# TensorE's instruction stream in the channel-mixing stage of a decoder block: written out in full, or as a loop of five trips

## The chip, the cores and the metric

The kernel runs on one core of one Trainium2 chip. The metric is the device time of one execution in microseconds, as a median of several runs. A profile of one execution is read beside it.

## The reference, cut to what matters

One decoder layer on 256 tokens of width 2048, all in fp32. A token-mixing part (sparse attention, retention, cross-attention, gates, output projection) is followed by the channel-mixing part, where the change is:

```python
h2 = rmsnorm(x, g_pre_ffn[l])
u = causal_dwconv(h2 @ w_up[l], conv_w[l], conv_b[l])        # w_up 2048 x 11264
u_gate, u_val = jnp.split(u, 2, axis=-1)
f = (jax.nn.gelu(u_gate, approximate=True) * u_val) @ w_down[l]   # w_down 5632 x 2048
x = x + rmsnorm(f, g_post_ffn[l])
```

## The kernel before

Every weight matrix is streamed from HBM once, in chunks of 512 KB (512 rows by 256 columns, or 128 partitions by 4 by 256). Four chunks are a quad, and there are four slots: `wraw` takes the raw chunk, ScalarE rounds it into `whi` (L461), VectorE writes the remainder `wlo = wraw - whi` (L679), and TensorE multiplies. Each fp32 product is three matmuls, high by high, high by low and low by high (L1064 to L1066 in `chunk_t`, L1077 to L1079 in `chunk_n`), each of 128 rows by 128 columns by 256. A chunk is 24 matmuls, and each has a weight load ahead of it. TensorE waits for a chunk on the semaphore `lo_done` (L1058, L1071); the SyncE queue loads the next chunk into a slot when VectorE is done with it; ScalarE refills `whi` when TensorE is done with the chunk (`pe_done`).

Most stages are loops (`Fori`) on every engine. In a loop the semaphore values depend on the loop's register, so the engine's sequencer computes them (records ALU_OP and FUSED_REGOPS) and ends each trip with a COMPARE_BRANCH. TensorE's loops before the channel mixing have bodies of two quads (192 matmuls a trip; with attention heads in between, at L1261, some 232).

The channel mixing has `STEPS` = 11 steps of 512 hidden columns. A step's up part is four quads (`up_quads`, 384 matmuls), its down part is eight chunks (`down`, 192 matmuls). The up part of step s+1 runs before the down part of step s. SyncE has one loop of 10 trips over these steps, ScalarE and VectorE one loop of 5 trips with two steps in each. TensorE's program for the same 10 steps is a Python loop, so its instructions are written out one after the other, with constants in all waits. `transpose_tiles` and the waits on the transposed tiles (`s_trl`) belong to the first quad of step 0 alone, which is ahead of the loop in either form.

Of the kernel before, what the change touches and what calls it, by code (L numbers as in the profile page):

```python
# [44 lines left out]
STEPS = FF // 512  # L45
# [17 lines left out]
Q0, G0 = {}, {}  # L63
# [62 lines left out]
def build(nc, x, mem, w_in, cmp_pe_k, cmp_w1_k, cmp_w2_k, cmp_pe_v, cmp_w1_v, cmp_w2_v, rel_bias,  # L126
# [3 lines left out]
    with ctx:  # L130
# [103 lines left out]
        def up_group(s):  # L234

            return 2 * s + G0["up0"] // 2
# [816 lines left out]
        def _(pe):  # L1053
# [15 lines left out]
            def chunk_n(q, c, b, hi_, lo_, k0, first, last):  # L1069

                pe.wait_ge(lo_done, 4 * q + (c + 1))  # L1071
                for k in range(CK):
                    for t in range(TT):
                        xh, xl = hi_(k0 + k)[:, t * P:(t + 1) * P], lo_(k0 + k)[:, t * P:(t + 1) * P]
                        wh, wl = whi[:, c, k, :], wlo[:, c, k, :]
                        o = bank(b, t)
                        T.matmul(o, xh, wh, start=first and k == 0 and t == 0, stop=False, skip_group_check=True)  # L1077
                        T.matmul(o, xh, wl, start=False, stop=False, skip_group_check=True)  # L1078
                        e = T.matmul(o, xl, wh, start=False, stop=last and k == CK - 1, skip_group_check=True)  # L1079
                e.then_inc(pe_done, 1)  # L1080
# [17 lines left out]
            def quad(chunk, q, b, before, x_, between={}, tiles_ready=None):  # L1098

                if -1 in between:  # L1100
                    between[-1]()
                bank_free(b, before)
                for c in range(4):
                    if tiles_ready is not None:

                        pe.wait_ge(tiles_ready[0], tiles_ready[1] + 2 * c + 2)
                    chunk(q, c, b, *x_, 4 * c, c == 0, c == 3)
                    if c in between:
                        between[c]()
# [7 lines left out]
            def transpose_tiles(src, n, pairs):  # L1117

                for k in pairs:
                    if k in (0, 4):  # L1120

                        pe.wait_ge(s_xn, len(NORM_PARTS) * n + k // 2 + 2)
                    if k == 5 and n == 1:

                        pe.wait_ge(s_gt, 1)
                    if k >= 6:

                        pe.wait_ge(s_trl, KT * n // 2 + k - 5)
                    for u in range(2):
                        for t in range(TT):  # L1130
                            e = T.transpose(bank(2 + k % 6, u)[:, t * P:(t + 1) * P], src[:, t, (2 * k + u) * P:(2 * k + u + 1) * P], eye[:, :])  # L1131
                    e.then_inc(s_tr, 1)
# [49 lines left out]
            with pe.Fori(0, 2) as i:  # L1182
                for j in range(2):
                    m, q = 2 * i + j, 2 * i + (Q0["nq"] + j)
# [55 lines left out]
            for m, (kind, n) in enumerate(MIX):  # L1240
                q, g = Q0["mix"] + m, G0["mix"] + n
# [18 lines left out]
            for g, ph in enumerate(("rqk", "rv")):  # L1260
                with pe.Fori(0, 2) as i:  # L1261
                    for j in range(2):
                        h, q = 2 * i + (HPG * g + j), 2 * i + (Q0[ph] + j)
# [43 lines left out]
            with pe.Fori(0, 2) as i:  # L1307
                for j in range(2):
                    r, q = 2 * i + j, 2 * i + (Q0["bg0"] + j)
# [40 lines left out]

            def up_quads(q, s):
                for n in range(4):
                    if s == 0 and n == 0:
                        transpose_tiles(M, 2, range(4))
                        quad(chunk_t, q, 0, up_group(s), H, {0: lambda: transpose_tiles(M, 2, (4, 5)),
                                                            1: lambda: transpose_tiles(M, 2, (6, 7))}, tiles_ready=(s_trl, KT))
                        continue
                    quad(chunk_t, q + n, n % 2, up_group(s) + n // 2, H)

            def down(q, s, u):  # L1360


                pe.wait_ge(s_al, s + 1)
                for g in range(8):
                    pe.wait_ge(s_dn, 8 * s + g + 1)
                    chunk_n(q + g // 4, g % 4, 2 + g % 4, *YR, 4 * u, True, True)

            up_quads(Q0["up0"], 0)
            for s in range(STEPS - 1):
                q = Q0["ffn"] + 6 * s  # L1370
                up_quads(q, s + 1)
                down(q + 4, s, s % 2)
            down(Q0["dn"], STEPS - 1, 0)


# [51 lines left out]
```

## Time and profile before

| | |
|---|---|
| median of 3 runs | 1836.57 us (1835.57 to 1837.01) |
| the profiled execution | 1836.57 us |
| its span, first to last instruction | 1834.6 us |
| TensorE matmuls, busy | 1767.9 us (96%), 14505 |
| VectorE, ScalarE busy | 1058.8 us (58%), 789.7 us (43%) |
| mean granted TensorE clock | 0.987 |

Matmuls overlap in the pipeline: one takes about 283 ns from start to modelled end, and the next starts before that. So the busy share hides small gaps, and how fast TensorE goes is read from the number of matmuls in a stretch. The ten steps that the change touches lie between 1106.4 and 1797.6 us.

### The profile page before, as it was taken

How to read it: one execution, taken by the hardware profiler on the slowest of the kernel's cores; microseconds unless marked ns; L12 is line 12 of the kernel's file. 1: busy time of each engine (PE TensorE's matmuls, PEld its weight loads, DVE VectorE, ACT ScalarE, POOL GpSimd, SP SyncE). 2: the span in 40 equal slices, each digit the busy share in tenths (PEclk: the TensorE clock that was granted, in tenths of full speed). 3: DMA queues.
4: the chain of work that ended last, by engine and by line, in shares of the span. 5: the costliest groups of instructions: out<-in, count | busy, mean ns of one | idle time of the engine just before them, and what ended most of it. 6: DMA issues, size and time to landing. Idle time of an engine off the chain costs nothing.

```text
span 1834.6 us, 36700 instructions
## 1 busy us (share of the span) xinstructions
PE 1767.9 (96%) x14505; PEld 1756.2 (96%) x14505; DVE 1058.8 (58%) x1321; ACT 789.7 (43%) x1036; POOL 41.1 (2%) x47
## 2 busy tenths in 40 slices
PE   6499999999999999999999799999999999999997
PEld 6499999899999999999999799999999999999997
DVE  5254547666566454464474566665665665665666
ACT  5243335444433434434444454444444444444443
POOL 0000100000031000000000000000000000000000
PEclk9799999999999999999999999999999999999999
DMA  8665547644565566666567456555555555556553
GB/s 248 125 191 180 157 141 238 209 120 144 165 191 150 183 183 183 195 195 183 168 196 230 153 159 184 184 184 184 183 182 185 180 183 184 182 183 183 184 184 115
DMA packets 321448, 327.99 MB, mean 179 GB/s; under 512 B 12239, under 2 KB 318528, under 8 KB 320832
## 3 DMA queue, kind: packets, MB, share of 16 engines
q1 hardware_dynamic: 321344, 326.45, 58.0%
q8 instruction: 84, 1.38, 0.3%
q14 instruction: 20, 0.16, 0.0%
HBM read 321.69 MB, written 3.67 MB: 177 GB/s over the span
## 4 chain that ended last, share of the span: by engine, by line
PE 53%; issue 41%; DMA 2%; DVE 2%; SPq 1%; ACT 0%; POOL 0%; DVEq 0%; POOLq 0%; ACTq 0%
PE bank L1064 11%; PE bank L1066 11%; PE bank L1065 11%; PE bank L1077 5%; PE bank L1079 5%; PE bank L1078 5%; DMA wraw<-in_w_in 1%; SPq L255 1%; DVE arena L970 0%; PE bank L1131 0%; PE bank L1193 0%; PE bank L1295 0%; PE bank L1274 0%; PE bank L1211 0%; DMA work<-in_g_pre_ffn 0%
## 5 line engine op out<-in xcount | busy, mean ns | idle before, releaser
L679 DVE TENSOR_TENSOR wlo<-wraw,whi 128x1024 fp32r<-128x1024 f32 x592 | 729.4, 1237 | 626.2 <-ACT whi L461 624.4
L461 ACT ACTIVATE whi<-wraw 128x1024 fp32r<-128x1024 f32 x592 | 625.4, 1059 | 918.7 <-PE bank L1066 620.9
L1064 PE MATMUL bank<-h_hi,whi 128*128 128x256 f32 x2688 | 765.8, 285 | 0.6 <-DVE h_lo L718 0.4
L1065 PE MATMUL bank<-h_lo,whi 128*128 128x256 f32 x2688 | 761.4, 283 | 0.0
L1066 PE MATMUL bank<-h_hi,wlo 128*128 128x256 f32 x2688 | 761.4, 283 | 0.0
L1064 PEld LDWEIGHTS bank<-h_hi,whi 128*128 128x128 f32 x2688 | 516.8, 192 | 2.2 <-issue 1.2
L1065 PEld LDWEIGHTS bank<-h_lo,whi 128*128 128x128 f32 x2688 | 516.7, 192 | 0.2
L1066 PEld LDWEIGHTS bank<-h_hi,wlo 128*128 128x128 f32 x2688 | 516.6, 192 | 0.0
L1077 PE MATMUL bank<-whi,r_hi 128*128 128x256 f32 x704 | 199.2, 283 | 0.0
L1078 PE MATMUL bank<-wlo,r_hi 128*128 128x256 f32 x704 | 199.2, 283 | 0.0
L1079 PE MATMUL bank<-whi,r_lo 128*128 128x256 f32 x704 | 199.2, 283 | 0.0
L1077 PEld LDWEIGHTS bank<-whi,r_hi 128*128 128x128 f32 x704 | 135.2, 192 | 0.0
L1078 PEld LDWEIGHTS bank<-wlo,r_hi 128*128 128x128 f32 x704 | 135.2, 192 | 0.0
L1079 PEld LDWEIGHTS bank<-whi,r_lo 128*128 128x128 f32 x704 | 135.2, 192 | 0.0
L1064 PE MATMUL bank<-m_hi,whi 128*128 128x256 f32 x384 | 108.7, 283 | 0.0
L1065 PE MATMUL bank<-m_lo,whi 128*128 128x256 f32 x384 | 108.7, 283 | 0.0
L1066 PE MATMUL bank<-m_hi,wlo 128*128 128x256 f32 x384 | 108.7, 283 | 0.0
L1077 PE MATMUL bank<-whi,m_hi 128*128 128x256 f32 x384 | 108.7, 283 | 0.0
L1078 PE MATMUL bank<-wlo,m_hi 128*128 128x256 f32 x384 | 108.7, 283 | 0.0
L1079 PE MATMUL bank<-whi,m_lo 128*128 128x256 f32 x384 | 108.7, 283 | 0.0
L1077 PE MATMUL bank<-whi,h_hi 128*128 128x256 f32 x320 | 92.0, 288 | 0.1
L1079 PE MATMUL bank<-whi,h_lo 128*128 128x256 f32 x320 | 90.8, 284 | 0.0
(202 smaller groups left out, 1759.9 us busy)
## 6 DMA issues: line engine op xcount, KB each, us to landing
wraw<-in_w_in SPq DMA_DIRECT2D x200, 512.0 KB, 3.6
wraw<-in_w_up SPq DMA_DIRECT2D x176, 512.0 KB, 3.7
wraw<-in_w_down SPq DMA_DIRECT2D x88, 512.0 KB, 3.4
wraw<-in_w_mem_kv SPq DMA_DIRECT2D x32, 512.0 KB, 3.4
wraw<-in_w_o SPq DMA_DIRECT2D x32, 512.0 KB, 3.4
wraw<-in_w_br_mem SPq DMA_DIRECT2D x16, 512.0 KB, 3.4
wraw<-in_w_br_nsa SPq DMA_DIRECT2D x16, 512.0 KB, 3.5
wraw<-in_w_br_ret SPq DMA_DIRECT2D x16, 512.0 KB, 3.4
```

The costliest lines, as they stand in the source:

```text
L255: sp.dma_start(wraw[:, c], src(c)).then_inc(loaded[c], 16)
L461: nc.scalar.activation(whi[:, c], wraw[:, c], ACT.Copy).then_inc(hi_done, 1)
L679: V.tensor_tensor(wlo[:, c], wraw[:, c], whi[:, c].bitcast(F32), ALU.subtract).then_inc(lo_done, 1)
L1064: T.matmul(o, wh, xh, start=first and k == 0 and t == 0, stop=False, skip_group_check=True)
L1065: T.matmul(o, wh, xl, start=False, stop=False, skip_group_check=True)
L1066: e = T.matmul(o, wl, xh, start=False, stop=last and k == CK - 1, skip_group_check=True)
L1077: T.matmul(o, xh, wh, start=first and k == 0 and t == 0, stop=False, skip_group_check=True)
L1078: T.matmul(o, xh, wl, start=False, stop=False, skip_group_check=True)
L1079: e = T.matmul(o, xl, wh, start=False, stop=last and k == CK - 1, skip_group_check=True)
```

## The change

The Python loop over ten steps becomes a `Fori` of five trips with two steps in each. The wait values that were constants (`q`, `s`) become register expressions, and the test for the first quad of step 0 asks whether `s` is a plain integer. The order of matmuls and all operands stay as they were; no other engine's program is touched.

```diff
             def up_quads(q, s):
                 for n in range(4):
-                    if s == 0 and n == 0:
+                    if isinstance(s, int) and n == 0:
                         transpose_tiles(M, 2, range(4))
...
             up_quads(Q0["up0"], 0)
-            for s in range(STEPS - 1):
-                q = Q0["ffn"] + 6 * s
-                up_quads(q, s + 1)
-                down(q + 4, s, s % 2)
+            with pe.Fori(0, (STEPS - 1) // 2) as i:
+                for u in range(2):
+                    q = 12 * i + (Q0["ffn"] + 6 * u)
+                    up_quads(q, 2 * i + (u + 1))
+                    down(q + 4, 2 * i + u, u)
             down(Q0["dn"], STEPS - 1, 0)
```

## Rows read from the trace of the kernel before

**Rows 1.** The page: span, busy time by engine, TensorE in 40 slices, granted clock.
```profile
span 1834.6 us, 36700 instructions
PE 1767.9 (96%) x14505; PEld 1756.2 (96%) x14505; DVE 1058.8 (58%) x1321; ACT 789.7 (43%) x1036; POOL 41.1 (2%) x47
...
PE   6499999999999999999999799999999999999997
...
PEclk9799999999999999999999999999999999999999
```

**Rows 2.** What TensorE's matmuls waited for: us in total, times, longest.
```profile
PE bank L1131 <- ACT sig L509: 23.3, 1, 23.3
PE bank L1131 <- DVE arena L711: 14.6, 2, 11.7
PE bank L1139 <- DMA work<-in_g_pre_ffn: 10.7, 1, 10.7
PE bank L1255 <- DVE wlo L679: 1.8, 2, 1.4
PE bank L1320 <- DVE work L881: 1.3, 3, 0.5
PE bank L1193 <- DVE arena L690: 1.1, 1, 1.1
PE bank L1273 <- DVE arena L690: 0.9, 1, 0.9
```

**Rows 3.** Windows: a looped stretch, then written-out ones.
```profile
core 0: us, PE busy (x) PEld busy (x) DVE busy (x) ACT busy (x) POOL busy (x), PEclk, DMA share, GB/s
696.40:765.50 69.10, 69.10 (x578) 69.10 (x577) 29.42 (x24) 28.31 (x31) 0.00 (x0) 1.00 0.64 197
1106.40:1175.50 69.10, 69.10 (x578) 69.10 (x577) 45.10 (x55) 33.37 (x40) 0.00 (x0) 1.00 0.60 184
1106.40:1797.60 691.20, 691.20 (x5762) 691.20 (x5761) 431.30 (x514) 312.86 (x355) 0.00 (x0) 1.00 0.59 183
```

**Rows 4.** TensorE's sequencer by line (PEldq): ns min/median/max, first and last start.
```profile
L1113 PEldq FUSED_REGOPS  x19: 41/41/46, 99.3 to 1019.3; - x19
L1113 PEldq ALU_OP  x19: 32/32/32, 122.3 to 1042.0; - x19
L1113 PEldq COMPARE_BRANCH  x19: 76/208/243, 122.4 to 1042.1; - x19
...
L1058 PEldq ALU_OP  x144: 32/32/42, 102.1 to 947.0; - x144
L1058 PEldq FUSED_REGOPS  x48: 46/46/60, 99.4 to 938.4; - x48
...
L1071 PEldq ALU_OP  x54: 32/32/36, 148.2 to 1039.1; - x54
L1071 PEldq EVENT_SEMAPHORE  x95: 51/51/51, 295.1 to 1817.8; - x95
...
L1261 PEldq COMPARE_BRANCH  x4: 76/142/211, 379.5 to 477.2; - x4
```

**Rows 5.** The same query, written-out stretch 1106.4 to 1797.6 us only.
```profile
L1058 PEldq EVENT_SEMAPHORE  x40: 51/51/51, 1106.5 to 1763.1; - x40
...
L1071 PEldq EVENT_SEMAPHORE  x80: 51/51/51, 1152.5 to 1794.8; - x80
```

**Rows 6.** The matmul that ends the last loop at L1113.
```profile
L1079 PE MATMUL bank<-whi,m_lo x384: 279/283/283, 147.7 to 1044.0; 128*128 128x256 f32 x192
```

**Rows 7.** DMA by queue over the whole span: packets, MB, share.
```profile
q8 instruction: 84, 1.38, 0.3%
q14 instruction: 20, 0.16, 0.0%
```

**Rows 8.** DMA by queue, 1106.4 to 1797.6 us.
```profile
q1 hardware_dynamic: 126733, 125.86, 58.1%
q8 instruction: 46, 0.75, 0.4%
```

**Rows 9.** DMA by queue, 348 to 380 us: first trip of the loop at L1261.
```profile
q1 hardware_dynamic: 3912, 3.89, 41.7%
q8 instruction: 2, 0.03, 0.4%
```

**Rows 10.** DMA by queue, 380 to 412 us: second trip (no instruction queue answered).
```profile
q1 hardware_dynamic: 4052, 4.02, 42.4%
```

**Rows 11.** DMA issues: KB each, median us from issue to landing.
```profile
wraw<-in_w_up SPq DMA_DIRECT2D x176, 512.0 KB, 3.7
wraw<-in_w_down SPq DMA_DIRECT2D x88, 512.0 KB, 3.4
...
arena<-in_x SPq DMA_DIRECT2D x8, 512.0 KB, 7.2
...
out_y<-arena SPq DMA_DIRECT2D x4, 256.0 KB, 2.8
...
work<-in_g_pre_mix SPq DMA_DIRECT2D x1, 8.0 KB, 6.7
```

**Rows 12.** What waited for TensorE and its feeders, 1106.4 to 1797.6 us.
```profile
ACT whi L461 <- PE bank L1066: 257.9, 160, 1.9
DVE wlo L679 <- ACT whi L461: 252.8, 188, 1.7
ACT whi L461 <- PE bank L1079: 119.9, 79, 1.9
```

**Rows 13.** Windows around one stall: the stall, the stretch after, the next.
```profile
329.60:331.40 1.80, 0.38 (x4) 0.17 (x3) 1.23 (x1) 0.99 (x2) 0.00 (x0) 1.00 1.06 362
331.40:334.80 3.40, 3.40 (x15) 3.24 (x16) 2.17 (x2) 2.20 (x3) 0.00 (x0) 0.50 1.04 320
334.80:338.20 3.40, 3.40 (x28) 3.23 (x28) 3.06 (x4) 1.53 (x3) 0.00 (x0) 1.00 0.97 299
```

## The prediction

> **What bounds the kernel now.** I read the page first: TensorE's matmuls are busy for 1767.9 of 1834.6 us [rows 1], and no other engine is above 58%. Then the waits of TensorE's matmuls [rows 2]: the long ones belong to the start and to the norm ahead of the channel mixing, and none lies in the ten steps that change. Then the windows, for the count of matmuls, since a busy TensorE can hide gaps [rows 3]. The written-out stretch has 5762 matmuls in 691.2 us, 119.96 ns for each. A looped stretch, the last three of four trips of a loop at L1113, has 578 matmuls in 69.1 us; a written-out window of the same width has 578 too. So TensorE starts a matmul every 120 ns in both forms, at a granted clock of 1.00, which is the 2.4 GHz level. In the written-out steps there is no gap that a new program could remove. Everything else follows TensorE: ScalarE and VectorE spend hundreds of microseconds waiting there [rows 12], and the data queue has a share of 0.59 [rows 3].
>
> From this follows: whatever the loop adds on TensorE, and its own work does not cover, is added in full to the time. Nothing downstream can give it back, because TensorE has no idle time in that stretch to catch up in.
>
> **The cover.** The sequencer of TensorE works ahead of the matmuls. The last branch of the loops at L1113 starts at 1042.1 us [rows 4], and the last matmul of that same loop starts at 1044.0 us [rows 6]. The sequencer was 1.9 us ahead, some 16 matmuls at 120 ns. A taken branch takes 208 ns as a median and one not taken 76 ns [rows 4]; that fits in 1.9 us, and this is why the looped window [rows 3] shows nothing of it. A pause of the sequencer costs only what is over 1.9 us.
>
> **The change, part by part.** *Removed:* no matmul, weight load or wait. The written-out program shrinks to a fifth. *Register work added:* in a step 16 chunk waits of the up part, at 32 ns each (L1058, ALU_OP), 4 quad waits at 46 ns (FUSED_REGOPS), and in the down part 8 chunk waits and 8 waits for VectorE's additions, at 32 ns each (L1071, ALU_OP) [rows 4]. That is 0.51 + 0.18 + 0.51 = 1.2 us a step, 12 us over ten steps. I cost it at nothing. What hides it is the sequencer's lead: the looped window [rows 3] carries the same ALU_OP per chunk and loses no matmul. The down part is denser, 32 + 32 ns and an EVENT_SEMAPHORE of 51 ns in each chunk of 2.88 us, or 4%; the 51 ns is there already in the written-out form, 80 times [rows 5]. If that cover were gone, the price is the 12 us.
>
> *Branches:* five, four of them taken, 0.2 us each, inside the 1.9 us by themselves.
>
> *Instruction supply:* this is the part that matters. The queue q8 moved 84 packets, 1.38 MB, so 16.4 KB a packet [rows 7], and 46 of them fall in the written-out stretch [rows 8]. In that stretch TensorE runs 2 x 5762 matmuls and weight loads and 40 + 80 EVENT_SEMAPHOREs [rows 3, 5], 11,644 instructions, 253 for each packet. So q8 carries TensorE's program, in pages of about 256 instructions, each fetched about 15 us after the one before it. In the loop at L1261 the first trip brings 2 pages [rows 9] and the second, over the same code, brings none [rows 10]. That body has some 232 matmuls, with loads 464, and 40 sequencer records: about 500 instructions, two pages. Pages that were run are thus kept for a while, at least two of them behind the current one.
>
> The new body is far larger: two steps are 1152 matmuls, with loads 2304, and some 100 waits and register operations, together 2400 instructions or 9.4 pages of 256. No loop in this trace goes back further than two pages. Whether a page 9.4 pages back is still there the trace doesn't show. If it is there, the back edge costs nothing. If it isn't, the sequencer has to ask for the page and wait for it at each of the four taken back edges, and it can't ask earlier, since up to the branch it reads ahead in the old direction. I take it that it isn't there: between two and more than nine pages back, nine is the large number, and a store that kept everything would be more than four times the body that we see kept.
>
> For that page no row has the time from request to use. The nearest rows are DMA transfers from issue to landing [rows 11]. A store of 256 KB over 16 DMA engines is 16 KB for each, as large as a page, and takes 2.8 us on quiet queues. A weight chunk of 512 KB takes 3.4 to 3.7 us on the queues as loaded as they will be here. At the kernel's start 8 KB take 6.7 us and 512 KB take 7.2 us. From below, the price is nothing. I take 3.4 us, since it belongs to the loaded queue and to the same stage, and add 0.2 us for the branch. Less the cover of 1.9 us, 1.7 us are left at each edge, and 4 x 1.7 = 6.8 us in all. The ends: 0, and 7.2 + 0.2 - 1.9 = 5.5 us an edge.
>
> A stall can cost more than itself. After 1.4 us of waiting at L1255 [rows 2] the granted clock was 0.50, the 1.2 GHz level, for 3.4 us, in which 15 matmuls started instead of 28 [rows 13]: 13 x 0.12 = 1.6 us more. After the 0.9 us wait at L1273 [rows 2] no such stretch appears in the page's clock row [rows 1]. A stall of 1.7 us that ends a long full stretch is between these for me, and I leave the fall out of the forecast and hold it in the range: with it, each edge costs 3.3 us and the total is 13.2 us, 1849.8 us.
>
> The Trainium skill speaks on this in "Runtime: NRT & Kernel Launch", section "Instruction fetch mechanics": TensorE's instruction memory is 128 KiB, 2048 instructions, a FIFO refilled in blocks of 16 KiB, and a taken branch to a page outside the window stalls until a DMA has brought that page. The packet size in the trace agrees. By its 2048 instructions the body of 2400 wouldn't fit, so every trip would fetch all its pages again. The same section puts the window at two pages; the second trip that fetched nothing, over a body of two pages, neither needs nor excludes that.
>
> **The sum.** The profiled execution took 1836.57 us, which is the median of the three runs, and its span is 1834.6 us; 2.0 us lie around it. 1836.57 + 6.8 = 1843.4 us, or 0.37% more. Behind each stall ScalarE's `whi`, VectorE's `wlo` and the next weight loads are late by the same 1.7 us, and that costs nothing more, as all of them wait for TensorE [rows 12].
>
> **The rivals.**
> *No visible change.* The page is kept, or it comes within the 1.9 us of lead. For it: pages are kept over two trips [rows 9, 10], and no loop edge in the trace costs a matmul [rows 3]. Against it: the body is over four times as large as any seen, and the smallest transfer time is 2.8 us [rows 11]. Time: 1836.6 us. It decides if the request takes less than 1.9 + 0.9 us, since 4 x 0.9 us is 0.2%.
> *Register work shows.* The 12 us are not covered: 1848.6 us. For it only the denser down part; against it the looped window [rows 3].
> *A deep stall.* The edge needs more than one page in a row, or a request costs what transfers cost at the start: 5.5 us an edge plus 1.6 us of low clock, 4 x 7.1 = 28 us, 1865 us. For it: the transfers at the start of the kernel [rows 11]. Against it: those queues had several megabytes ahead of them, and here the share is 0.59.
> *Faster.* A fifth of the program is fetched, so 38 pages fewer compete with the weights if the loop's pages are kept. Against it: TensorE waits for no weight there [rows 2], and q8 has a share of 0.4% [rows 8]. It could give nothing that I can name; 1836 us at best.
>
> **How the numbers follow.** Exposed fetch of 0.9 to 4.4 us an edge: 0.50. No visible change: 0.32. Deep stall: 0.10. Register work: 0.04. Faster by something unnamed: 0.04. Within 0.2% (3.7 us, about what runs of this kernel can tell from no change) is the second case; slower is the sum 0.64. The forecast is the first case, whose own range is 1840.2 to 1854 us. The whole range reaches down to the case of no change, whose runs go to 1835.6, and up to 4.4 us an edge, 1854 us.
>
> **What would show it.** In the changed kernel's trace: if the page isn't kept, q8 still has about 46 packets in the ten steps and some 84 in all, else about 10 there and 48 in all. Four gaps in the matmuls, 138 us apart, near 1244, 1383, 1522 and 1661 us, put down to issue, of about 1.7 us each; between them 120 ns a matmul. The COMPARE_BRANCH of the new loop takes some 3.6 us if the page is waited for in it, 0.2 us if not. A clock of 0.50 after a gap tells the second price. I am wrong if the gaps are missing, if they are longer than 4 us, or if the matmul count per microsecond falls between them.

## The result, and the profile after

The looped kernel takes 1865.38 us as a median of 4 runs (1863.12 to 1865.78), the kernel before 1836.47 us. The ratio is 1.0156, with a 95% interval of 1.0142 to 1.0171: 28.9 us slower. The forecast was 1843.4 us, with a range up to 1854 us.

The page after, with the lines that answer to [rows 1, 7]:

```profile
span 1862.0 us, 36931 instructions
PE 1775.8 (95%) x14505; PEld 1763.1 (95%) x14505; DVE 1057.9 (57%) x1321; ACT 789.5 (42%) x1036; POOL 42.2 (2%) x47
...
PE   7599999999999999999999799989999998999997
...
PEclk9799999999999999999999899999999999999999
...
q8 instruction: 96, 1.57, 0.3%
```

The count of matmuls is the same and the busy time hardly differs, but eights stand in three slices of TensorE's row after the dip at the norm, where before were nines. The instruction queue has 12 packets more, not fewer. The waits of TensorE's matmuls, against [rows 2], have three new rows:

```profile
PE bank L1065 <- issue: 9.6, 4, 2.6
PE bank L1064 <- DVE wlo L679: 7.5, 3, 2.6
PE bank L1064 <- issue: 2.6, 2, 2.3
```

Eight of these nine waits are two gaps at each of four places; the ninth, of 0.3 us, lies outside the loop, and the kernel before has one like it (`PE bank L1064 <- issue: 0.2, 1, 0.2`). The middle row names `wlo`, and that is a coincidence: ScalarE and VectorE refill a slot when TensorE is done with its chunk, so the `wlo` that ended last there belongs to the fourth chunk of the quad, and the first matmul behind the gap reads the first one. TensorE's sequencer shows what it was, in the records of the loop's own line, L1369 in the changed kernel:

```profile
L1369 PEldq FUSED_REGOPS  x5: 68/68/83, 1104.9 to 1684.0; - x5
L1369 PEldq ALU_OP  x5: 32/32/32, 1243.0 to 1823.9; - x5
L1369 PEldq COMPARE_BRANCH  x5: 83/4311/4545, 1243.1 to 1824.0; - x5
```

The branch that is not taken takes 83 ns; the median of the five is 4311 ns, and the four taken ones lie between 4.2 and 4.5 us, where a taken branch took 208 ns in [rows 4]. The timeline of the matmuls at the first back edge (start, duration, line):

```profile
1245.03 0.28 PE L1079 MATMUL bank<-whi,r_lo 128*128 128x256 f32 x1
1247.60 0.38 PE L1064 MATMUL bank<-h_hi,whi 128*128 128x256 f32 x1 [2.29 <-issue]
1247.81 0.28 PE L1065 MATMUL bank<-h_lo,whi 128*128 128x256 f32 x1
1247.93 0.28 PE L1066 MATMUL bank<-h_hi,wlo 128*128 128x256 f32 x1
1248.05 0.28 PE L1064 MATMUL bank<-h_hi,whi 128*128 128x256 f32 x1
1250.91 0.37 PE L1065 MATMUL bank<-h_lo,whi 128*128 128x256 f32 x1 [2.58 <-issue]
1251.08 0.41 PE L1066 MATMUL bank<-h_hi,wlo 128*128 128x256 f32 x1
1251.30 0.41 PE L1064 MATMUL bank<-h_hi,whi 128*128 128x256 f32 x1
```

The last matmul of the trip starts at 1245.03 us, 1.9 us after the branch began: the lead is what the prediction read. A gap follows, then four matmuls, then a second gap. After it a matmul starts every 213 ns in place of 120. The windows of the same kernel, first an undisturbed trip, then the stretch behind each of the four edges:

```profile
1104.70:1242.90 138.20, 138.20 (x1154) 138.20 (x1154) 87.98 (x106) 64.39 (x75) 0.00 (x0) 1.00 0.59 184
1250.90:1257.30 6.40, 6.39 (x34) 6.39 (x34) 0.84 (x1) 1.06 (x1) 0.00 (x0) 0.57 0.02 5
1396.90:1400.30 3.40, 3.35 (x18) 3.34 (x18) 0.00 (x0) 0.00 (x0) 0.00 (x0) 0.57 0.04 14
1541.70:1546.70 5.00, 4.92 (x24) 4.92 (x24) 0.00 (x0) 0.45 (x1) 0.00 (x0) 0.51 0.02 6
1687.00:1690.00 3.00, 2.90 (x14) 2.90 (x14) 0.00 (x0) 0.00 (x0) 0.00 (x0) 0.51 0.12 40
```

Inside a trip the loop form costs nothing: 1154 matmuls in 138.2 us are 119.8 ns each. Behind the edges 34 + 18 + 24 + 14 = 90 matmuls took 17.8 us, which at 120 ns would have been 10.8: 7.0 us of low clock, in two longer and two shorter stretches. The eight gaps, less 120 ns for each, sum to 20.7 us: the first ones 2.5 to 2.8 us, the second ones 2.3 to 2.8 us. Together 27.7 us. From the loop's start to its last branch pass 719.1 us (1104.9 to 1824.0), against 691.2 us before [rows 3], so 27.9 us are to be explained.

### The profile page after: what moved, and what is told of

It is laid out like the page before. It is cut to its first block, busy times and chain, and to the rows that moved or that the text cites. A ratio compares the mean times of both kernels' runs of the same rounds, so it can differ in the third digit from the quotient of the medians.

```text
span 1862.0 us, 36931 instructions
## 1 busy us (share of the span) xinstructions
PE 1775.8 (95%) x14505; PEld 1763.1 (95%) x14505; DVE 1057.9 (57%) x1321; ACT 789.5 (42%) x1036; POOL 42.2 (2%) x47
## 4 chain that ended last, share of the span: by engine, by line
PE 51%; issue 42%; DVE 2%; DMA 2%; SPq 1%; ACT 1%; POOL 0%; DVEq 0%; POOLq 0%; ACTq 0%
PE bank L1064 11%; PE bank L1066 11%; PE bank L1065 11%; PE bank L1077 5%; PE bank L1079 5%; PE bank L1078 5%; DMA wraw<-in_w_in 1%; SPq L255 1%; DVE wlo L679 1%; DVE arena L970 0%; ACT whi L461 0%; PE bank L1131 0%; PE bank L1193 0%; PE bank L1295 0%; PE bank L1274 0%
## 5 line engine op out<-in xcount | busy, mean ns | idle before, releaser
L1064 PE MATMUL bank<-h_hi,whi 128*128 128x256 f32 x2688 | 769.0, 286 | 10.4 <-DVE wlo L679 7.5
L1065 PE MATMUL bank<-h_lo,whi 128*128 128x256 f32 x2688 | 764.6, 284 | 9.6 <-issue 9.6
L1064 PEld LDWEIGHTS bank<-h_hi,whi 128*128 128x128 f32 x2688 | 520.0, 193 | 12.8 <-DVE wlo L679 8.1
L1065 PEld LDWEIGHTS bank<-h_lo,whi 128*128 128x128 f32 x2688 | 519.8, 193 | 0.2
L1064 PE MATMUL bank<-m_hi,whi 128*128 128x256 f32 x384 | 108.7, 283 | 0.0
L1065 PE MATMUL bank<-m_lo,whi 128*128 128x256 f32 x384 | 108.7, 283 | 0.0
```

Source lines behind the costliest of these rows:

```text
L1064: T.matmul(o, wh, xh, start=first and k == 0 and t == 0, stop=False, skip_group_check=True)
L1065: T.matmul(o, wh, xl, start=False, stop=False, skip_group_check=True)
```

## The experiments

A page is, as in the prediction, 256 instructions, one packet of the instruction queue. The head is the first instruction of the loop's body, the target of the back edge.

The theory after this result (A): a taken back edge whose page is no longer held waits for that page inside the branch. Of its 4.3 us the lead covers 1.9, and the first matmul starts 0.3 us after the branch, 0.12 of which is its normal pitch: 2.6 us. The second gap comes from where the loop's head lies. From the head to the second gap the sequencer ran 11 instructions: 2 register operations, 4 matmuls with their loads, and one more load. If the head lies 11 instructions ahead of a page boundary, the next page is wanted at once, and it isn't held either. The rivals: two pages are always needed after a miss (B), the cost sits in register waits (C).

**e1, the head moved behind the boundary.** Two redundant waits make one instruction here (the 278 waits of e2 are 139 records in its trace), so 32 waits shift the head by 16 instructions.

```diff
             up_quads(Q0["up0"], 0)
+            for _ in range(32):
+                pe.wait_ge(s_eye, 16)
             with pe.Fori(0, (STEPS - 1) // 2) as i:
```

> 16 redundant waits ahead of the loop shift its head from 11 instructions ahead of a page boundary to 5 behind it. Theory A (each taken back edge misses its page, 4.2 us in the branch less 1.9 us of lead = 2.5 us; the second gap of 2.7 us is there only because the head's page ends after 11 instructions, so that the next page is asked for too late): one gap of about 2.5 us an edge, no second one, 4 x 2.5 us plus at most 4 x 3 us of low clock, 1846 to 1853 us. Rival B (after a miss two pages are always needed in a row, wherever the head lies): two gaps an edge as in the changed kernel, 1865 us.

1849.36 us, ratio 1.0069 (1.0052 to 1.0086). One gap at each edge, the branch as long as before:

```profile
PE bank L1064 <- DVE wlo L679: 5.2, 2, 2.7
PE bank L1064 <- issue: 4.8, 3, 2.4
...
L1371 PEldq COMPARE_BRANCH  x5: 83/4282/4621, 1242.8 to 1809.6; - x5
...
q8 instruction: 92, 1.51, 0.3%
```

Four of the five waits are the four edges; the fifth, of 0.2 us, lies outside the loop. The rows of the second gap (L1065) are gone, four packets are gone, and so are 16 us, by 16 added instructions that do nothing. B falls. The clock fell behind two of the four gaps only.

**e2, the head in the middle of a page.** The same edit with 278 waits, 139 instructions.

> 139 redundant waits put the head in the middle of a page, 128 instructions (64 matmuls, 7.7 us) ahead of its end. Theory A: the second page is asked for when the sequencer reaches that end, which is up to 1.9 us ahead of the matmuls; if the sequencer has its lead back by then, the page comes late by 4 - 1.9 us and a second gap of 1.5 to 2.5 us is seen some 7 us after the first; if pages are asked for one page ahead, so on entry of the head's page, there is no second gap: 1846 to 1853 us. Rival B: both gaps right after the edge, 1865 us.

1866.85 us, ratio 1.0168 (1.0151 to 1.0185): by its time this would speak for B, and the trace says otherwise.

```profile
PE bank L1064 <- issue: 18.0, 4, 13.3
...
PE bank L1064 <- DVE wlo L679: 4.8, 2, 2.4
...
L1370 PEldq EVENT_SEMAPHORE  x139: 51/51/51, 1106.3 to 1121.5; - x139
...
1121.90:1125.40 3.50, 3.45 (x16) 3.46 (x17) 0.00 (x0) 0.00 (x0) 0.00 (x0) 0.50 0.00 0
```

The 139 waits took 15.2 us in one piece, 0.11 us each, far over the lead of 1.9 us, and made a gap of 13.3 us that belongs to the experiment. The granted clock fell inside this gap and stayed at 0.50 for 3.5 us behind it, in which 16 matmuls started. At the four edges there is one gap each, and so B falls here too; the total of this run can't be compared with the others. I should have spread the waits; e6 and e7 do.

**e3, one taken edge.** Four steps a trip, two trips, and the last two steps written out.

```diff
-            with pe.Fori(0, (STEPS - 1) // 2) as i:
-                for u in range(2):
-                    q = 12 * i + (Q0["ffn"] + 6 * u)
+            with pe.Fori(0, 2) as i:
+                for u in range(4):
+                    q = 24 * i + (Q0["ffn"] + 6 * u)
+                    up_quads(q, 4 * i + (u + 1))
...
```

> Two trips of four steps and two steps written out: one taken back edge in place of four, with the same head. Theory A (the cost sits in the taken edges): 1836.5 + 7.2 = 1843.7 us, 87 packets on the instruction queue. Rival C (the cost sits in the register waits of the loop form): eight of ten steps keep it, 1836.5 + 0.8 x 29 = 1860 us.

1842.60 us, ratio 1.0035 (1.0020 to 1.0049), 88 packets, one place with two gaps of 2.5 and 2.1 us. The cost goes with the number of taken edges, and C falls: 6.2 us for one edge against 28.9 for four.

**e6 and e7, the distance to the boundary.** The head of the changed loop, but 59 and 27 instructions ahead of a boundary, with waits that cost nothing where they stand.

```diff
+            PADS = [7, 7, 7, 7, 7, 7, 7, 7, 7, 7, 7, 7, 6, 6, 6, 6]
...
+                if isinstance(q, int) and Q0["up0"] <= q < Q0["up0"] + 4:
+                    for _ in range(2 * PADS[4 * (q - Q0["up0"]) + c]):
+                        pe.wait_ge(s_eye, 16)
...
+            for _ in range(200):
+                pe.wait_ge(s_eye, 16)
             up_quads(Q0["up0"], 0)
```

This is e6, with 100 instructions where TensorE waits for the norm and 108 spread over the 16 chunks of step 0. In e7 `PADS` has nines and eights, 140 instructions.

> 208 redundant waits ahead of the loop, 100 of them where TensorE idles for the norm and the rest in sixes and sevens between the chunks of step 0, put the head 59 instructions (some 28 matmuls, 3.4 us) ahead of a page boundary. Theory A, as the last runs leave it (the page behind the head's is asked for on entry of the head's page and can be run 3.6 us later): first gap 2.6 us, second gap 0 to 0.4 us; 4 x 2.8 us plus at most 4 x 1.5 us of low clock, 1847 to 1854 us. Rival I (that page is asked for only when the sequencer has run out of the head's page): second gap of 2 us or more, 1856 us and above.

> The same with 240 waits: the head lies 27 instructions (some 12 matmuls, 1.5 us) ahead of the boundary. Theory A: second gap 3.6 - 1.5 = 2.1 us, 4 x 4.7 us plus 4 to 8 us of low clock, 1859 to 1863 us. Rival J (the second gap needs only a head close to the boundary and has one size, 2.7 us): 1862 to 1865 us.

e6: 1850.61 us, ratio 1.0085 (1.0068 to 1.0102), one gap at each edge. e7: 1856.39 us, ratio 1.0113 (1.0096 to 1.0129). In e7 twelve matmuls run between the gaps, at the three edges that have a second one, as counted ahead, and the second gap is shorter than in the changed kernel:

```profile
1247.37 0.38 PE L1069 MATMUL bank<-h_hi,whi 128*128 128x256 f32 x1 [2.46 <-DVE wlo L679]
...
1248.79 0.38 PE L1071 MATMUL bank<-h_hi,wlo 128*128 128x256 f32 x1
1250.28 0.37 PE L1069 MATMUL bank<-h_hi,whi 128*128 128x256 f32 x1 [1.11 <-issue]
```

Over the pitch of 120 ns the four second gaps of e7 are 1.4, 0.8, 1.4 and 0 us; I expected 2.1, so the page came sooner than I took it to. Its time lies below what A and J expected, nearer to A. Together: 11 instructions, 2.0 to 2.8 us (the changed kernel, e3 and e4 below); 27, 0 to 1.4 us; 59, none. The page behind the head's is asked for when the head's page is entered, and what the head's page still holds of work covers it. e1 shows the request itself: its head's page lasts for 251 instructions, some 15 us, and yet the second packet after the first edge starts between 1247 and 1249 us, where the matmuls resume at 1247.45 us:

```profile
q8 instruction: 1, 0.02, 2.7%
```

**e4, a smaller body.** The up part of a step as an inner loop, so that the outer body shrinks from 2374 to 1596 instructions.

```diff
-                    up_quads(q, 2 * i + (u + 1))
-                    down(q + 4, 2 * i + u, u)
+                    if u in (0, 1):
+                        with pe.Fori(0, 2) as a:
+                            for j in range(2):
+                                quad(chunk_t, 12 * i + 2 * a + (Q0["ffn"] + 6 * u + j), j,
+                                     4 * i + a + (2 * (u + 1) + G0["up0"] // 2), H)
...
+                        down(q + 4, 2 * i + u, u)
```

> The up part of each step becomes an inner loop of two trips, so the outer body has 1596 instructions, 6.2 pages, in place of 2374, 9.3 pages; the same matmuls, more branches. Theory D (eight pages, 2048 instructions, are kept): no edge misses, some 46 packets on the instruction queue in all, 1836.5 us. Rival E (fewer than six are kept): the four outer edges miss as before, 1848 to 1865 us, and about 75 packets or more.

1864.79 us, ratio 1.0156 (1.0139 to 1.0173). D, as I stated it, falls: 6.2 pages are within eight, and the branches still missed.

```profile
L1369 PEldq COMPARE_BRANCH  x5: 76/4065/4513, 1243.8 to 1824.7; - x5
...
q8 instruction: 81, 1.33, 0.3%
```

But 6.2 pages from 11 instructions ahead of a boundary touch eight pages, and the page ahead is held too.

**e5, three sizes.** The down part becomes an inner loop as well, with four chunks a trip, and the loops of gates 1 and 2 get four quads a body.

```diff
-                    quads(chunk_t, f"bg{n}", 4, H)
+                    with pe.Fori(0, 2) as i:
+                        for j in range(4):
+                            quad(chunk_t, 4 * i + (Q0[f"bg{n}"] + j), j % 2, 2 * i + (G0[f"bg{n}"] // 2 + j // 2), H)
...
-                    down(q + 4, 2 * i + u, u)
...
+                    if u in (0, 1):
+                        with pe.Fori(0, 2) as a:
+                            for g in range(4):
+                                if g == 0:
+                                    pe.wait_ge(s_al, 2 * i + (u + 1))
+                                pe.wait_ge(s_dn, 16 * i + 4 * a + (8 * u + g + 1))
+                                chunk_n(12 * i + a + (Q0["ffn"] + 6 * u + 4), g, 2 + g, *YR, 4 * u, True, True)
```

> Three body sizes in one kernel, each with its own back edges. The loops of gate 1 and gate 2 get bodies of four quads, 788 instructions, which lie over 4 pages (one taken edge each); up and down parts of the ten steps are inner loops, so the outer body has 1205 instructions and lies over 5 pages (four taken edges). Loops over 3 pages are kept in every run so far, the body of 6.2 pages was not. Theory F (four pages are held, one of them the page ahead): all six edges miss, branches of 4.2 us, 6 x 2.6 us plus low clock, 1852 to 1860 us. Theory G (five or six held): the two edges of gate 1 and 2 take 0.2 us, the four outer edges miss, 1847 to 1853 us. Theory H (seven or eight held, the miss of 6.2 pages being due to the page ahead and the head's part page): no edge misses, 1836.5 us.

1835.96 us, ratio 1.0003 (0.9993 to 1.0012). All branches are short, over four pages (L1337) and over five (L1371), and the instruction queue moves 47 packets:

```profile
L1337 PEldq COMPARE_BRANCH  x4: 83/147/221, 717.7 to 902.0; - x4
...
L1371 PEldq COMPARE_BRANCH  x5: 76/208/208, 1243.0 to 1795.9; - x5
...
q8 instruction: 47, 0.77, 0.2%
```

**e8 and e9, the limit.** e8 is e4 with the 32 redundant waits of e1: it has 16 instructions more and lies over seven pages in place of eight. e9 is e5's outer loop at the place of the changed kernel's, over six pages.

> The kernel with the up parts as inner loops (outer body 1599 instructions, which missed when it lay over 8 pages), shifted by 16 redundant waits, so that it lies over 7 pages. Theory K (eight pages are held, one of them the page ahead): 7 + 1 fit, no edge misses, 47 to 50 packets, 1836 us. Rival L (fewer than eight are held): four misses, one gap of 2.6 us each since the head is 5 instructions behind a boundary, 1847 to 1851 us, 78 packets or more.

> Up and down parts as inner loops at the place of the changed kernel's loop: the outer body of 1205 instructions lies over 6 pages. Theory K: 6 + 1 fit, no edge misses, 45 packets, 1836 us. Rival L with six pages held: four misses with two gaps each, since the head is 11 instructions ahead of a boundary, 1863 to 1866 us.

e8: 1836.49 us, ratio 1.0005 (0.9995 to 1.0015). e9: 1836.88 us, ratio 1.0005 (0.9996 to 1.0015). e8's branches and instruction queue:

```profile
L1371 PEldq COMPARE_BRANCH  x5: 76/207/208, 1243.7 to 1796.6; - x5
...
q8 instruction: 45, 0.74, 0.2%
```

The same loop, but for the 16 added instructions, takes 1864.79 us over eight pages and 1836.49 us over seven. So eight pages fit, the page ahead included: theory K, which was no more than a guess until then. The packets bear out the page ahead. These are the instruction queue's packets in the second trip of the changed kernel (11 pages, 1243 to 1389 us), in that of e4 (8 pages, the same times), and in the first trip of e8 (7 pages, 1106.7 to 1244 us):

```profile
q8 instruction: 12, 0.20, 0.5%
q8 instruction: 9, 0.15, 0.4%
q8 instruction: 7, 0.11, 0.3%
```

Where the back edge misses, a trip fetches every page that it touches and one more; in e4 the ninth packet starts between 1388 and 1389.7 us, ahead of the next branch at 1389.8 us. In e8 the head's page was there already, so the seven are the other six and the page ahead, and from 1244 to 1806 us the queue has no packet: all eight stayed. No version is faster than the kernel before; there was no gap to remove.

## Why the prediction was wrong

- *TensorE is the bound, and no gap is there to remove; register work and waits are covered.* Right: 119.8 ns a matmul inside the loop, and e5 with still more branches is as fast as before.
- *The lead of 1.9 us.* Right, at all four edges within 0.1 us (at the first, 1243.1 to 1245.03 us).
- *A page 9.4 pages back isn't held.* Right, but the argument for it, size alone, was thin. The body has 9.3 pages by the program, and it touches 11. By the Trainium skill, "Runtime: NRT & Kernel Launch", section "Instruction fetch mechanics", TensorE holds 2048 instructions in blocks of 16 KiB: e8 and e4 agree, seven pages and one ahead fit and eight and one ahead don't. The same section of the Trainium skill has a taken branch stall when its target is outside a window of two pages; the traces don't agree, as loops over four to seven pages branched back in 0.2 us.
- *The price of the page, 3.4 us and 0.2 us for the branch.* Too small: the branches took 4.2 to 4.5 us, and the first gap was 2.6 us on average where I had 1.7. Over four edges that is 3.6 us.
- *"I take 3.4 us ... 1.7 us are left at each edge."* This is the step that failed. It prices one page an edge, and there were two: the second gap gave 4 x 2.6 = 10.3 us. I named more than one page in a row only in the rival of the deep stall, and did not look for where the head lies. It could have been looked for: the fetches on q8 come one at each boundary, and in the trace of the kernel before one of them starts between 1108 and 1109 us, some 2 us behind the place where the loop begins (1106.5 us). e1, the same loop with one page an edge, takes 1849.36 us, which is inside the range; the second page and the low clock at every edge took the time out of it.
- *The fall of the clock left out of the forecast.* Wrong as well: 7.0 us. The reason given, that a stall of 1.7 us lies between the waits of 0.9 and 1.4 us, doesn't hold: it is longer than both, and the clock had fallen after the wait of 1.4 us. (The page's clock row, with slices of 46 us, can't show a stretch of 3.4 us either; a window of 3.4 us behind the wait at L1273 has a clock of 1.00, so that reading itself is right.) With one gap of 2.4 to 2.9 us at each edge the clock fell at two edges of four (e1, e2, e6); with two gaps in a row it fell at all four.
- *The rival of the deep stall,* 28 us, has the right total and nearly the right parts (measured: 5.2 us an edge and 1.8 us of clock). It named more than one page in a row, but took its 5.5 us from the price of a slow transfer, so its size is in part luck; I gave it 0.10, and the range left it out.
- *What would show it.* Four places 138 us apart, put down to issue: right, but with about 145 us between them, as each adds 7. "Some 84 packets in all": 96, because each of the four further trips fetches 12, for 9.3 pages of body: the first and the last page in part, and the page ahead.

6.8 + 3.6 + 10.3 + 7.0 = 27.7 us, of 28.9 measured.

## What to carry to other kernels

On TensorE, which has no idle time here, a loop was free as long as its whole body, counted in the instruction pages that it touches and with one page ahead, was still held at the back edge; look at the time of the taken COMPARE_BRANCH and the packets of the instruction queue. If the body is too large, an inner loop or a few instructions of padding can bring it under the limit, and the position of the head decides whether a miss costs one page or two. What is added as padding has to be spread where the sequencer has lead to spare.

## What the runs showed of the hardware

- TensorE's sequencer held eight pages of 16 KB, one of them the page ahead: back edges of a loop over seven took 0.21 us with no packet (e8), over eight 4.1 to 4.5 us with nine packets a trip (e4).
- After a miss the next page is asked for on entry of the first; work of 59 instructions hid it (e6), after work of 11 a second gap of 2.0 to 2.8 us was left (changed kernel, e3, e4).
- A wait that is already satisfied is recorded with 51 ns, and 139 in a row took 15.2 us, 0.11 us each.
- After a gap of about 2.6 us the granted clock went to 0.50 (the 1.2 GHz level) at two edges and not at the other two, in the same kernel (e1, e2, e6). What decides that stays open.
